# Query projection of the experts on weighed but unscaled tokens, first half of the features first

### What is the reference?

```python
def rmsnorm(x, g):                      # x / sqrt(mean(x*x) + eps) * g
    ...
x = x + peer(rmsnorm(x, g_ffn), w_peer_q, peer_keys, peer_u, peer_v)

def block(xb):                          # xb: normed tokens
    q = (xb @ w_q).reshape(Tb, PEER_HEADS, 2, PEER_HALF)
    s = jnp.einsum('thpc,hpnc->thpn', q, sub_keys)
    sv, si = lax.top_k(s, PEER_TOPK)
    cand = sv[:, :, 0, :, None] + sv[:, :, 1, None, :]
    ...
    top, pos = lax.top_k(cand, PEER_TOPK)
    gate = jax.nn.softmax(top, axis=-1)
    act = gelu(einsum('td,thkd->thk', xb, expert_u[eidx]))
    return einsum('thk,thkd->td', gate * act, expert_v[eidx])
```

### Which lines change?

The gain is multiplied into `x` without the norm's factor (`weigh_half`), half of the features at a time. The first half is turned inside the second chunk of `xo`, the second half between the first query quarters, and the query products of the first four blocks run on the first half of the features before the second. The sums of squares move behind the first query blocks. The factor is the same for all scores of a row; it enters as the scale of the softmax's exponential, and by eight VectorE blocks (`normed_block`), put between blocks of the choice, that make the normed tokens for the experts' first weights. TensorE spreads the factor over the partitions (`spread_norm`). The query loops of TensorE and GpSimd are unrolled, and several buffers move.

```diff
# TensorE
+                def turn_first_half(k):
+                    if k in (2, 3, 4):
+                        t = k - 2
+                        pe.wait_ge(first_half_ready, 3 * l + t + 1)
+                        turn_half(l, 0, t, a_bank(AJ[f"fh{l}"] + t)).then_inc(a_filled, 2 if t == 2 else 1)
+                token_major(f"xo{l}", f"xo{l}", 0, TILES, k_ready=lambda k: features[k] + 1)
+                token_major(f"xo{l}", f"xo{l}", 1, TILES, base=3, after_row=turn_first_half)
...
             def peer(l, norm):
-                u_transposes(f"fn{l}", norm)
...
+FIRST_PQ = [(m, 2 * half + q) for half in range(2) for m in range(4) for q in range(2)]
...
+                for s, (m, q) in enumerate(FIRST_PQ):
+                    if s == 4:
+                        turn_second_half(0)
+                        turn_second_half(1)
+                    if s == 6:
+                        turn_second_half(2)
+                    if s == 8:
+                        pe.wait_ge(d_emptied, DJ[f"fn{l}"] + 4)
...
+                    if q == 3 and m:
+                        key_products(m - 1)
+                for m in range(4, HP):
+                    split_block(None, 0, split_base(l, m), a_bank(AJ[f"pq{l}"] + m), parts=(xT_hi, xT_lo))
+                    if m == SPREAD_AT + 1:
+                        spread_norm()
+                    key_products(m - 1)
+                key_products(HP - 1)
+                pe.wait_ge(tokens_split, KD * (l + 1))
# ScalarE
+                keep_pq(0)
+                act.activation(small[:, 54:55], one_c, ACT.Sqrt)
+                first_pq(14)
+                first_pq(15)
+                keep_pq(1)
+                row_stats(f"fn{l}", 0)
...
-                act.activation(s_gate, s_gate, ACT.Exp).then_inc(exp_ready, 1)
+                act.activation(s_gate, s_gate, ACT.Exp, scale=rstd[:, 2:3]).then_inc(exp_ready, 1)
...
-                norm_stats(f"fn{l}")
                 peer(l)
# VectorE
+                add_to_x(f"xo{l}", (0,))
+                dve.wait_ge(gain_loaded[gidx % 2], 16 * ((gidx + 1) // 2))
+                for t in range(3):
+                    weigh_half(0, t)
+                for t in range(3):
+                    lower_half(0, t)
+                add_to_x(f"xo{l}", (1,), (0, 1))
+                weigh_half(1, 0)
+                weigh_half(1, 1)
+                add_to_x(f"xo{l}", (1,), (2,))
+                weigh_half(1, 2)
+                for t in range(3):
+                    lower_half(1, t)
...
+            def normed_block(l, b):
+                if b == 0:
+                    bank = full(DJ[f"pq{l}"] + SPREAD_AT)
+                    dve.tensor_copy(rstd_spread, bank[:, 0:TOK]).then_inc(d_emptied, 2)
+                    dve.wait_ge(d_emptied, DJ[f"pq{l}"] + SPREAD_AT + 2)
+                whole = square_out[:, b % 2 * 512:b % 2 * 512 + TOK]
+                step(dve.tensor_tensor(whole, xT_hi[:, b, :].bitcast(F32), xT_lo[:, b, :].bitcast(F32), ALU.add))
+                step(dve.tensor_tensor(whole, whole, rstd_spread, ALU.mult))
+                step(dve.tensor_copy(uT_hi[:, b, :], whole))
+                dve.tensor_tensor(uT_lo[:, b, :], whole, uT_hi[:, b, :].bitcast(F32), ALU.subtract).then_inc(tokens_split, 1)
...
             def choose(l):
                 for i in range(4):
                     for r in range(4):
+                        if 4 * i + r == SPREAD_AT - 1:
+                            norm_rows(l)
+                        if SPREAD_AT <= 4 * i + r < SPREAD_AT + KD:
+                            normed_block(l, 4 * i + r - SPREAD_AT)
...
             def peer(l, norm):
-                scale_rows(f"fn{l}", norm, 4 if l == 0 else 8)
-                empty_transposes(f"fn{l}", TILES)
```

More of the change, by code:

```diff
@@ L141, with pq_used, key_job @@
         _lo, _used, _prev = _lo + 16, _used + (12 if by_feature(_n) else 14), job_after(_n, _i)
+FIRST_PQ = [(m, 2 * half + q) for half in range(2) for m in range(4) for q in range(2)]
+SPREAD_AT = 5
+def pq_used(s):
+    return sum(q < 3 for m, q in FIRST_PQ[:s + 1])
+def key_job(l, m):
+    return DJ[f"pq{l}"] + m + (2 if m >= SPREAD_AT else 0)
 def split_base(l, block):
@@ L465, in turned, with turned_half @@
                     yield n, TURNED[stage] + k, bank, uT_hi[:, 4 * q:4 * q + 4, off:off + rows], uT_lo[:, 4 * q:4 * q + 4, off:off + rows]
+        def turned_half(l, half, t):
+            off, rows = TILES[t]
+            bank = psum[:, ABANKS[(AJ[f"fh{l}"] + t) % 4] if half == 0 else DBANKS[(DJ[f"fn{l}"] + t) % 4], :]
+            return (bank.rearrange("p (b c) -> p b c", c=P)[:, :, 0:rows], xT_hi[:, 4 * half:4 * half + 4, off:off + rows],
+                    xT_lo[:, 4 * half:4 * half + 4, off:off + rows])
         def lower_group(eng, name, local, i):
@@ L722, in lower_parts @@
                                            ).then_inc(w_lo_ready, 1)
-                with pool.Fori(0, 2) as i:
-                    for m in range(8):
-                        lower_parts(i, 8, m, W[(WC[f"pq{l}"] + m // 4) % 2], m % 4)
+                for s, (m, q) in enumerate(FIRST_PQ):
+                    pool.wait_ge(w_hi_ready, split_base(l, 0) + s + 1)
+                    pool.tensor_tensor(split_pair(s % 4, 1), quarter(W[WC[f"pq{l}"] % 2], m, q), split_pair(s % 4, 0).bitcast(F32),
+                                       ALU.subtract).then_inc(w_lo_ready, 1)
+                for m in range(4, HP):
+                    lower_parts(None, 0, m, W[(WC[f"pq{l}"] + m // 4) % 2], m % 4)
                 with pool.Fori(0, AHEAD // 4) as i:
@@ L816, in u_transposes, with split_block @@
                 transposes(stage, lambda t, rows, b: u[0:rows, t, b * P:(b + 1) * P], TILES, 3 * norm, u_ready)
-            def split_block(i, per, base, bank, filled=a_filled, quarters=range(4), turned_tiles=None):
+            def split_block(i, per, base, bank, filled=a_filled, quarters=range(4), turned_tiles=None, parts=(uT_hi, uT_lo)):
+                part_hi, part_lo = parts
                 for q in quarters:
@@ L828, in split_block @@
                         hi, lo = split_pair(q, 0)[:, kk, :], split_pair(q, 1)[:, kk, :]
-                        pe.matmul(bank[:, 0:TOK], hi, uT_hi[:, k, :], start=k == 0, stop=False)
-                        pe.matmul(bank[:, 0:TOK], hi, uT_lo[:, k, :], start=False, stop=False)
-                        last = pe.matmul(bank[:, 0:TOK], lo, uT_hi[:, k, :], start=False, stop=k == KD - 1)
+                        pe.matmul(bank[:, 0:TOK], hi, part_hi[:, k, :], start=k == 0, stop=False)
+                        pe.matmul(bank[:, 0:TOK], hi, part_lo[:, k, :], start=False, stop=False)
+                        last = pe.matmul(bank[:, 0:TOK], lo, part_hi[:, k, :], start=False, stop=k == KD - 1)
                     last.then_inc(quarter_used if q < 3 else filled, 1)
@@ L874, in token_major @@
                         last.then_inc(quarter_used, 2)
+                    if after_row is not None:
+                        after_row(k)
             MT = ((0, P), (P, P))
@@ L1046, in attend, with turn_half @@
                 features = {2 * h + k - 2: n for n, h, k in av_order(l) if k >= 2}
-                for c in range(2):
-                    token_major(f"xo{l}", f"xo{l}", c, TILES, base=3 * c, k_ready=lambda k: features[k] + 1)
+                def turn_first_half(k):
[5 more added lines that the diff above has]
+                token_major(f"xo{l}", f"xo{l}", 1, TILES, base=3, after_row=turn_first_half)
+            def turn_half(l, half, t, bank):
+                rows = TILES[t][1]
+                for b in range(4):
+                    lo = half * 512 + b * P
+                    last = pe.transpose(bank[:, b * P:b * P + rows], u[0:rows, t, lo:lo + P], ident[0:rows, 0:rows])
+                return last
             def sample_bands():
@@ L1078, in peer, with turn_second_half @@
             def peer(l, norm):
-                u_transposes(f"fn{l}", norm)
[L1080 to L1094, removed]
+                def turn_second_half(t):
+                    pe.wait_ge(u_ready, 3 * norm + t + 1)
+                    turn_half(l, 1, t, d_bank(DJ[f"fn{l}"] + t)).then_inc(d_filled, 2 if t == 2 else 1)
@@ new lines, in key_products @@
+                def key_products(m):
+                    pe.wait_ge(a_emptied, AJ[f"pq{l}"] + m + 1)
+                    bank = d_bank(key_job(l, m))
+                    for t, (off, rows) in enumerate(TILES):
+                        at_row = NS * (m // 2 % 2) if t == 2 else 0
+                        last = pe.matmul(bank[at_row:at_row + rows, t * P:(t + 1) * P], pqT[:, m % 8, off:off + rows],
+                                         keysT[:, m, :], start=True, stop=True)
+                    last.then_inc(d_filled, 1)
@@ new lines, in spread_norm @@
+                def spread_norm():
+                    pe.wait_ge(rows_ready, 3 * l + 3)
+                    bank = d_bank(DJ[f"pq{l}"] + SPREAD_AT)
+                    for t, (off, rows) in enumerate(TILES):
```

(125 more changed lines are left out.)

33 lines of the change are left out of this document (18 added, 15 removed).

### What does the profiler show before the change?

How to read it: one execution, slowest core, us unless ns; L and a number is a source line. 1 busy time by engine, 2 the same in 40 slices (tenths; PEclk the granted TensorE clock), 3 DMA queues, 4 the chain that set the end, 5 groups by cost and what they waited for, 6 DMA issues and landing times.

```text
span 2396.5 us, 42926 instructions
## 1 busy us (share of the span) xinstructions
PE 2347.3 (98%) x13862; PEld 2090.3 (87%) x13862; DVE 1472.5 (61%) x3037; ACT 1279.2 (53%) x2864; POOL 1447.4 (60%) x1819
## 2 busy tenths in 40 slices
PE   7999999999999999999999999999999999999998
PEld 7766877999999999888887877999999999888886
DVE  3235354896753333788886553897764333688886
ACT  4444544456775555455545444456775555555554
POOL 6644736688668888774210336688668888774210
PEclk9999999999999999999999999999999999999999
DMA  6322533244788887999987333244788887899994
GB/s 222 118 106 76 209 137 124 92 163 153 251 275 282 260 280 241 328 336 333 352 324 289 142 141 115 77 161 150 232 304 259 271 273 246 314 350 322 359 336 158
DMA packets 219901, 548.72 MB, mean 229 GB/s; under 512 B 49601, under 2 KB 135617, under 8 KB 194446
## 3 DMA queue, kind: packets, MB, share of 16 engines
q1 hardware_dynamic: 78430, 377.19, 44.0%
q0 software_dynamic: 30768, 113.60, 12.7%
q10 hardware_dynamic: 110592, 56.63, 9.2%
HBM read 478.81 MB, written 68.55 MB: 228 GB/s over the span
## 4 chain that ended last, share of the span: by engine, by line
PE 71%; POOL 15%; issue 8%; DVE 2%; ACT 1%; DMA 1%; POOLq 1%; SPq 0%; ACTq 0%; DVEq 0%
PE psum L1070 28%; POOL w_split L721 15%; PE psum L829 9%; PE psum L830 9%; PE psum L831 9%; PE psum L864 5%; PE psum L869 3%; PE psum L1128 2%; PE psum L1025 1%; DMA w_ring<-peer_v 1%; PE psum L1043 1%; POOL w_split L472 1%; PE psum L861 1%; POOLq L720 1%; ACT w_split L1261 0%
## 5 line engine op out<-in xcount | busy, mean ns | idle before, releaser
L721 POOL TENSOR_TENSOR w_split<-w_ring,w_split 128x256 fp32r<-128x256 f32 x1152 | 863.3, 762 | 244.3 <-ACT w_split L1404 178.2
L829 PE MATMUL psum<-uT_split,w_split 128*128 128x320 f32 x2560 | 811.8, 317 | 8.2 <-POOL w_split L472 4.7
L830 PE MATMUL psum<-uT_split,w_split 128*128 128x320 f32 x2560 | 794.6, 310 | 0.0
L831 PE MATMUL psum<-uT_split,w_split 128*128 128x320 f32 x2560 | 794.2, 310 | 0.0
L1404 ACT ACTIVATE w_split<-w_ring 128x256 fp32r<-128x256 f32 x1152 | 472.4, 418 | 450.1 <-PE psum L831 434.6
L829 PEld LDWEIGHTS psum<-uT_split,w_split 128*128 128x128 f32 x2560 | 484.1, 189 | 19.8 <-issue 8.8
L830 PEld LDWEIGHTS psum<-uT_split,w_split 128*128 128x128 f32 x2560 | 484.3, 189 | 0.1
L831 PEld LDWEIGHTS psum<-uT_split,w_split 128*128 128x128 f32 x2560 | 483.7, 189 | 0.0
L1070 PE MATMUL psum<-v_hl,p_hl 128*128 128x512 f32 x2064 | 482.8, 389 | 0.8 <-DVE p_hl L2085 0.8
L1070 PEld LDWEIGHTS psum<-v_hl,p_hl 128*128 128x128 f32 x2064 | 386.9, 188 | 83.6 <-DVE p_hl L2085 1.6
L2079 DVE TENSOR_TENSOR arena<-arena 128x256 f32<-128x256 f32 x256 | 175.9, 724 | 327.6 <-ACT arena L1538 261.9
(11 more groups left out here) (299 smaller groups left out, 2563.7 us busy)
## 6 DMA issues: line engine op xcount, KB each, us to landing
w_ring<-peer_u SPq DMA_DIRECT2D x128, 1024.0 KB, 5.1
w_ring<-peer_v SPq DMA_DIRECT2D x256, 512.0 KB, 5.7
arena<-gates ACTq DMA_DIRECT2D x28, 1024.0 KB, 9.7
gates<-w_ring POOLq DMA_DIRECT2D x20, 1024.0 KB, 7.7
weighed<-arena ACTq DMA_DIRECT2D x36, 512.0 KB, 6.8
arena<-weighed SPq DMA_DIRECT2D x36, 512.0 KB, 7.4
w_ring<-w_pq SPq DMA_DIRECT2D x8, 2048.0 KB, 8.0
gates<-arena POOLq DMA_DIRECT2D x10, 1024.0 KB, 8.7
```

The costliest lines, as they stand in the source:

```text
L721: pool.tensor_tensor(split_pair(q, 1), quarter(raw, m, q), split_pair(q, 0).bitcast(F32), ALU.subtract).then_inc(w_lo_ready, 1)
L829: pe.matmul(bank[:, 0:TOK], hi, uT_hi[:, k, :], start=k == 0, stop=False)
L830: pe.matmul(bank[:, 0:TOK], hi, uT_lo[:, k, :], start=False, stop=False)
L831: last = pe.matmul(bank[:, 0:TOK], lo, uT_hi[:, k, :], start=False, stop=k == KD - 1)
```

### What were the times without the change?

| | |
|---|---|
| time, median of 3 runs | 2394.36 us (2388.32 to 2395.61) |
| the profiled execution's own time | 2398.09 us |
| its span | 2396.5 us |
| TensorE matmul busy | 2347.3 us (98%) |
| VectorE busy | 1472.5 us (61%) |
| ScalarE busy | 1279.2 us (53%) |
| GpSimd busy | 1447.4 us (60%) |
| TensorE, 366 to 388 us | 18.06 of 22.00 us busy, mean granted clock 0.92 |
| TensorE, 388 to 476 us | 86.91 of 88.00 us busy, mean granted clock 0.96 |
| VectorE, 388 to 476 us | 66.21 of 88.00 us busy |
| VectorE, 476 to 560 us | 82.83 of 84.00 us busy |

### Did it help?

Slower: a run takes 0.75% more time than it did.

The changed kernel takes 2411.95 us (median of 4 runs, 2407.76 to 2417.14) against 2394.99 us before (2388.32 to 2396.14). The ratio is 1.0075, with a 95% interval from 1.0061 to 1.0088: it is slower by 17 us.

What follows compares the result with a forecast made beforehand. TensorE first idles, then VectorE runs close behind it. Layer 0 3 + 3.5 = 6.5 us later, layer 1 -6 + 3.5 = 2.5 us earlier: about 4 us later, less 1 to 2 for unrolling: 2397 us, range 2384 to 2407.

Steps and rivals of the forecast that it cites:

- the slack: Slot transposes: VectorE's 9.45 us wait for TensorE takes in its lateness, so 3 to 4 us of delay come out.
- How late VectorE would be: End of the choice: first key product 3 us later (layer 0) or 6 us earlier (layer 1), plus 12 to 13 us.
- The term for one block: VectorE's norm blocks: four operations on 320 columns take about 1.7 us, eight blocks with the spreading about 16 us.
- The 4 us of the blocks that were to vanish in VectorE's waits for key products: Query stage: some 4 us of VectorE's block work absorbed in its waits after the first key product, leaving 12 to 13.
- The forecast of the start: First query product after attention's output product: about 2 us earlier in layer 0, almost 8 us earlier in layer 1.
- The first key product: Query stage: comes after twelve quarters instead of eight, about 3 us later in layer 0, about 6 us earlier in layer 1.
- Layer 0's stop at the gain load: GpSimd before layer 0's query products: the load waits for the last weighed tile; first subtraction only about 1 us earlier.
- The strongest other way: Both layers: VectorE's extra work fits its waits, TensorE sets the pace, 10 and 2 us won, 2382 us; faster: chance 0.27.
- The 1 to 2 us for the unrolled loops: Query loops of TensorE and GpSimd: unrolling them takes 1 to 2 us off the time.

### Why was the prediction wrong?

The prediction gave 2397 us, with a range to 2407; the kernel took 2411.95. The main cause of the loss is VectorE: its eight blocks of four operations that make the normed tokens hold TensorE up twice in each layer, for 4.4 us at a key bank and for 4.4 to 4.9 us ahead of the experts' first weights. TensorE's granted clock falls to half in the first of these pauses in layer 0 and just behind it in layer 1, and the first products behind the second run at the lower level (for 5.8 us in layer 0, which costs 2.5 us). Without the blocks the kernel took 2388.18 us against 2411.95 us with them; the kernel before with the same blocks added took 2412.75 us against 2393.24 us without.

- The step that failed is the slack. The prediction let VectorE end the choice late, took the 9.45 us that VectorE had waited at the slot transposes (where TensorE, after 33 blocks of the experts' first weights, turns the chosen indices and gates) as slack for that, and so left 3 to 4 us of delay in each layer; the earlier wait for the split tokens it named only as another place for the same 3 to 4 us. How late VectorE would be was forecast well: its terms give 15 to 16 us in layer 0 and 6 to 7 us in layer 1 against the kernel before, and VectorE ended the choice 14.2 and 6.5 us later. But it still waited 7.6 and 6.9 us at the slot transposes, where it had waited 9.45 and 9.4, so that TensorE reached them 12.4 and 4.0 us later; the forecast was 6.5 us later and 2.5 us earlier. The surplus had come out ahead of that place, where TensorE needs an emptied bank and the split tokens, and where the old kernel needed nothing from VectorE but banks. By themselves the blocks cost 12.2 us in layer 0 and 10.8 us in layer 1 instead of 3.5 each. A wait late in the chain is no slack for a need that the change puts earlier.
- The term for one block was too small. It was put at 1.7 us from the rate of adds out of PSUM. The four operations are busy for 20.5 us in eight blocks (2.6 us each); one block takes 3.2 us beside GpSimd's subtractions and 1.9 us while GpSimd rests. That the overlap is the cause is read from the trace; it was not tried by itself. The 4 us of the blocks that were to vanish in VectorE's waits for key products did: in layer 0 it waits 9.0 us for them without the blocks and 5.0 us with. But with the blocks VectorE ended the choice only 14.0 and 13.4 us later than without them, less than 20.5 us minus these 4; no run shows where the rest went. That its lateness came out as forecast is therefore in part luck.
- The forecast of the start held. It put the first query product 2 us earlier in layer 0 and almost 8 us earlier in layer 1; counted from the transposes of attention's weights it came 1.7 and 8.1 us earlier (53.4 against 55.1 us, 47.3 against 55.4 us). The first key product was put 3 us later and 6 us earlier; it came 2.4 us later and 5.3 us earlier. But the 3 us in layer 0 were not a loss: without the blocks that layer was 0.2 us longer than before.
- Layer 0's stop at the gain load (a load in GpSimd's queue that waits for the last weighed tile, with the first subtractions behind it) was seen, and priced about right: by the prediction it keeps layer 0's start from some 6 us that layer 1 gains. Moved behind the first subtractions, the load gave the changed kernel 7 to 8 us (2403.48 us), while the same move gave the old kernel nothing (2393.72 against 2393.37 us): the change exposed a wait that had been hidden.
- The strongest other way, that TensorE would set the pace in both layers and the time be 2382 us, is what comes when both obstacles are taken away: with no blocks and the load moved the kernel took 2381.68 us. That the numbers agree so closely is partly chance: it was put together from 10 us in layer 1 and 2 in layer 0, and the layers gained 6.9 and 7.4 us.
- The 1 to 2 us for the unrolled loops were not measured by themselves.

With the norm's factor applied to rows by ScalarE, the rows turned by TensorE and the load moved, 3.6 us of VectorE per layer in place of 20.5, the same idea takes 2384.34 us against 2393.37 us.

### What carries over to other kernels?

When a wait is moved off one engine by giving another more work, price that work at the place of its first reader and beside the engines that run there, not against the slack at the end of the chain. Here a factor per row was cheap while rows lay on partitions, and dear after they had been turned: scaling the rows on ScalarE and turning them by 24 more transposes kept each layer 1 to 2 us longer than leaving the factor out, and eight blocks on VectorE kept it 11 to 12 us longer. When a stage is started earlier, look at what else stands ahead of it in each queue; a load that cost nothing before cost 7 to 8 us here.

### What was not expected of the hardware?

- A VectorE operation of 320 columns with both inputs in SBUF (the product and the difference of a block) took 0.49 us while GpSimd rested and 0.9 us beside its subtractions; one of 256 columns out of PSUM took 0.41 to 0.42 us in both cases.
- The two pauses of layer 0 shared one fall of the clock: it fell to half in the idle 4.45 us ahead of the last key products, the six key products and the idle 4.44 us behind them passed at half, and the experts' first weights then ran at the 1.2 GHz level for 5.8 us (products 0.267 us apart, then 0.147). After the idle 5.86 us ahead of layer 0's first query product TensorE ran at it for 3 us.
